# The end of a mixture-of-experts block, cut into finer pieces

## The edit

Five things change, nearly all of them behind the last weights. (1) The last transfer of weights is issued as two of 1 MB, and the second waits on a semaphore of its own (`last_in`) ahead of the second half of its products. (2) The copy of the down products is shared in every expert: ScalarE copies bank 5 (512 columns), VectorE bank 6; VectorE's loop over the middle groups is written out. (3) The eight last spreading products each have a bank, and none waits for an add. (4) Squares and gate products go by 512 columns, behind the add of those columns; all the gate products are on GpSimd; the eight partial sums of squares are folded by one more VectorE reduction. (5) The scaling and the stores are in five pieces, the last two of 512 columns.

```diff
+        OUT_PARTS = ((0, 0, HALF), (0, HALF, D), (1, 0, HALF), (1, HALF, HALF + CH), (1, HALF + CH, D))
@@ sync, load
+                if isinstance(use, int) and (s, use) == ring_at(E - 1)(11):
+                    sp.dma_start(expert_slot(s)[:, 0:2048].unsqueeze(1), src[:, :, 0:2048]).then_inc(landed[s], 16)
+                    sp.dma_start(expert_slot(s)[:, 2048:4096].unsqueeze(1), src[:, :, 2048:4096]).then_inc(last_in, 16)
+                else:
+                    sp.dma_start(expert_slot(s).unsqueeze(1), src).then_inc(landed[s], 16)
@@ gpsimd
-            pool.wait_ge(summed, n_extra * 8 + (8 * PAIRS - 4))
-            nc.gpsimd.tensor_tensor(y_gained[:, 0, :], Y[:, 0, :], Gt[:, 1, :], ALU.mult).then_inc(gained, 1)
+            for n in range(8):
+                t, cols = n // 4, slice(CH * (n % 4), CH * (n % 4) + CH)
+                pool.wait_ge(summed, n_extra * 8 + (8 * (PAIRS - 1) + n + 1))
+                nc.gpsimd.tensor_tensor(y_gained[:, t, cols], Y[:, t, cols], Gt[:, 1, cols], ALU.mult).then_inc(gained, 1)
@@ scalar, down_copy
-                    ins = nc.scalar.copy(down_s[rows, (1 - r) if swapped else r, :], flat[rows, 2560:3584])
+                    ins = nc.scalar.copy(down_s[rows, (1 - r) if swapped else r, 0:CH], ps[rows, 5, :])
@@ scalar, the end
-            for t in range(TT):
-                act.wait_ge(summed, n_extra * 8 + (8 * PAIRS - 4 + 4 * t))
-                nc.scalar.activation(av[:, t, :], Y[:, t, :], ACT.Square,
-                                     accum_out=stats[:, 68 + t:69 + t]).then_inc(out_square, 1)
+            for n in range(8):
+                t, cols = n // 4, slice(CH * (n % 4), CH * (n % 4) + CH)
+                act.wait_ge(summed, n_extra * 8 + (8 * (PAIRS - 1) + n + 1))
+                nc.scalar.activation(av[:, t, cols], Y[:, t, cols], ACT.Square,
+                                     accum_out=stats[:, 72 + n:73 + n]).then_inc(out_square, 1)
@@ vector
+            def down_copy(at, p, swapped):
+                wait_products(dve, at, DOWN)
+                at_least(dve, spread, p * 8)
+                for r in range(2):
+                    rows = slice(64 * r, 64 * r + 64)
+                    ins = V.tensor_copy(down_s[rows, (1 - r) if swapped else r, CH:2 * CH], ps[rows, 6, :])
+                ins.then_inc(down_ready2, 1)
...
-            with dve.Fori(1, GROUPS - 1) as g:
+            for g in range(1, GROUPS - 1):
@@ vector, the end
+            LAST_BANK = (2, 3, 0, 1, 4, 7, 5, 6)
             for n in range(8):
-                add(n_extra + (PAIRS - 1), n)
-            dve.wait_ge(summed, n_extra * 8 + 8 * PAIRS)
-            ch.link(V.tensor_tensor(y_gained[:, 1, :], Y[:, 1, :], Gt[:, 1, :], ALU.mult))
-            dve.wait_ge(gained, 1)
-            dve.wait_ge(out_square, TT)
+                t, col = n // 4, CH * (n % 4)
+                dve.wait_ge(spread, n_extra * 8 + (8 * (PAIRS - 1) + n + 1))
+                part = Y[:, t, col:col + CH]
+                V.tensor_tensor(part, part, ps[:, LAST_BANK[n], :], ALU.add).then_inc(summed, 1)
+            dve.wait_ge(out_square, 8)
+            ch.link(V.tensor_reduce(stats[:, 68:70], stats[:, 72:80].rearrange("p (t m) -> p t m", t=TT), AX.X, ALU.add))
             ch.link(rsqrt_mean(stats[:, 4:6], stats[:, 68:70], D))
+            for t, c0, c1 in OUT_PARTS:
+                dve.wait_ge(gained, 4 * t + c1 // CH)
+                V.scalar_tensor_tensor(Y[:, t, c0:c1], y_gained[:, t, c0:c1], stats[:, 4 + t:5 + t], hv[:, t, c0:c1],
+                                       ALU.mult, ALU.add).then_inc(out_ready, 1)
@@ tensor
+            def spread_last(p):
+                pe.wait_ge(wpickT_ready, p + 1)
+                pe.wait_ge(summed, p * 8)
+                for n in range(8):
+                    t, h, cc = n // 4, n % 4 // 2, CH * (n % 2)
+                    M.matmul(ps[:, LAST_BANK[n], :], wpickT[:, h, P * t:P * t + P], down_s[:, h, cc:cc + CH],
+                             start=True, stop=True).then_inc(spread, 1)
@@ tensor, down
+                        if j and isinstance(i, int) and (i, q) == (E - 1, 11):
+                            pe.wait_ge(last_in, 16)
@@ tensor, the end
             pe.wait_ge(down_ready, n_extra + E)
-            spread_pair(n_extra + (PAIRS - 1), range(8))
+            pe.wait_ge(down_ready2, n_extra + E)
+            spread_last(n_extra + (PAIRS - 1))
```

More of the change, by code:

```diff
@@ L182, in hybrid_block @@
         chunk_in = [sem(f"chunk_in{s}") for s in range(2)]
+        last_in = sem("last_in")
         bias_in, gainrow_in = sem("bias_in"), sem("gainrow_in")
@@ L216, in hybrid_block @@
         hidT_done, hidT_ready = sem("hidT_done"), sem("hidT_ready")
-        down_ready = sem("down_ready")
+        down_ready, down_ready2 = sem("down_ready"), sem("down_ready2")
         spread, summed = sem("spread"), sem("summed")
@@ L327, in load @@
                     sp.wait_ge(slot_free[s], use + FREED[s])
-                sp.dma_start(expert_slot(s).unsqueeze(1), src).then_inc(landed[s], 16)
+                if isinstance(use, int) and (s, use) == ring_at(E - 1)(11):
[3 more added lines that the diff above has]
+                    sp.dma_start(expert_slot(s).unsqueeze(1), src).then_inc(landed[s], 16)
             def load_expert(at, e):
@@ L346, in _ @@
                     load_expert(extra_at(j), e)
-            for t in range(TT):
[L348 to L352, removed]
+            for n, (t, c0, c1) in enumerate(OUT_PARTS):
+                sp.wait_ge(out_ready, n + 1)
+                sp.dma_start(out_d[:, t, c0:c1], Y[:, t, c0:c1]).then_inc(stored, 16)
+            sp.wait_ge(stored, 16 * len(OUT_PARTS))
         @block.gpsimd
@@ L1168, in group @@
                     expert(i, None if m % 2 or (first and m == 0) else p - 1, first)
+                    down_copy(ring_at(i), p, m % 2)
             picks(0, range(2), slot_id[:, 0, :])
@@ L1185, in _ @@
                     expert(j + E, j + (PAIRS - 1))
-            dve.wait_ge(summed, n_extra * 8 + 8 * (PAIRS - 1))
+                    down_copy(extra_at(j), j + PAIRS, False)
+            LAST_BANK = (2, 3, 0, 1, 4, 7, 5, 6)
             for n in range(8):
-                add(n_extra + (PAIRS - 1), n)
-            dve.wait_ge(summed, n_extra * 8 + 8 * PAIRS)
-            ch.link(V.tensor_tensor(y_gained[:, 1, :], Y[:, 1, :], Gt[:, 1, :], ALU.mult))
-            dve.wait_ge(gained, 1)
-            dve.wait_ge(out_square, TT)
-            ch.link(rsqrt_mean(stats[:, 4:6], stats[:, 68:70], D))
[L1195 to L1199, removed]
+                t, col = n // 4, CH * (n % 4)
[4 more added lines that the diff above has]
+            ch.link(V.tensor_reduce(stats[:, 68:70], stats[:, 72:80].rearrange("p (t m) -> p t m", t=TT), AX.X, ALU.add))
+            ch.link(rsqrt_mean(stats[:, 4:6], stats[:, 68:70], D))
+            for t, c0, c1 in OUT_PARTS:
+                dve.wait_ge(gained, 4 * t + c1 // CH)
+                V.scalar_tensor_tensor(Y[:, t, c0:c1], y_gained[:, t, c0:c1], stats[:, 4 + t:5 + t], hv[:, t, c0:c1],
+                                       ALU.mult, ALU.add).then_inc(out_ready, 1)
         @block.tensor
@@ L1549, in down @@
                 at_least(pe, down_ready, i)
+                at_least(pe, down_ready2, i)
                 for q in range(8, 12):
@@ L1575, in group @@
                             pe.wait_ge(down_ready, i)
+                            pe.wait_ge(down_ready2, i)
                             spread_pair(p - 1, range(4))
@@ L1617, in _ @@
                     pe.wait_ge(down_ready, j + E)
+                    pe.wait_ge(down_ready2, j + E)
                     spread_pair(j + (PAIRS - 1), range(4))
```

## What the kernel has to compute

```python
comb = ...                        # per token: weights of its two experts of one group
y = jnp.zeros_like(t)             # t: 256 x 2048
for g in range(N_GROUPS):         # 4 groups of 4 experts
    h_gate = jnp.einsum('td,edf->etf', t, w_gate[g])      # 2048 -> 1024
    h_up = jnp.einsum('td,edf->etf', t, w_up[g])
    hid = jax.nn.silu(h_gate) * h_up * comb[:, g].T[:, :, None]
    y = y + jnp.einsum('etf,efd->td', hid, w_down[g])     # 1024 -> 2048
...
h = h + gt2 * rms_norm(y, g_ffn_post)                     # rms over the 2048 columns
```

## Baseline

| what | before |
|---|---|
| time, median of 3 runs | 1417.43 us (1414.04 to 1417.6) |
| the profiled execution: time / its span | 1414.41 us / 1411.7 us |
| DMA, mean over the span | 397 GB/s |
| busy: PE / DVE / ACT / POOL | 1244.7 / 397.5 / 179.7 / 29.4 us |
| PE in the chain that ended last / DMA in it | 55% / 38% of the span |
| mean of one add of 128x512 from PSUM, DVE L1142 | 686 ns |
| mean of one ACT pass over 128x512 from PSUM, ACT L635 | 598 ns |
| mean of one PE matmul of the spreading, PE L1509 | 627 ns (128 of them, two to a product) |

### One profiled run, no edit

The page is one execution under the profiler, slowest core; times in us unless marked ns, Lnnn a source line. Parts: engine busy times, 40 slices in busy tenths (PEclk is TensorE's granted clock), DMA queues, the critical chain, the costliest instruction groups (busy, mean ns, idle before and its releaser), DMA issues.

```text
span 1411.7 us, 12113 instructions
## 1 busy us (share of the span) xinstructions
PE 1244.7 (88%) x5128; PEld 524.9 (37%) x5128; DVE 397.5 (28%) x757; ACT 179.7 (13%) x323; POOL 29.4 (2%) x76
## 2 busy tenths in 40 slices
PE   4999699899998999998997888999779799877974
PEld 3444255544445436334432222533223263222321
DVE  5565777868837100020010020001002001000104
ACT  3102023311013102001100000200000030000001
POOL 1001000000001000000000000000000000000001
PEclk9999989999999999999999999999999999999997
DMA  9999974888998899999999999999999999999992
GB/s 384 427 426 381 411 293 199 362 353 363 427 426 361 342 400 428 425 428 429 428 426 429 429 426 429 429 425 428 429 426 429 429 426 427 429 428 426 428 422 85
DMA packets 40999, 561.04 MB, mean 397 GB/s; under 512 B 5040, under 2 KB 5056, under 8 KB 6640
## 3 DMA queue, kind: packets, MB, share of 16 engines
q1 hardware_dynamic: 37456, 523.29, 87.9%
q0 software_dynamic: 3040, 36.88, 6.4%
q10 hardware_dynamic: 448, 0.08, 0.0%
HBM read 558.10 MB, written 2.10 MB: 397 GB/s over the span
## 4 chain that ended last, share of the span: by engine, by line
PE 55%; DMA 38%; DVE 5%; issue 1%; ACT 1%; SPq 0%; DVEq 0%; ACTq 0%
DMA ring<-in_w_up 16%; PE ps L1535 16%; PE ps L1309 12%; PE ps L1560 11%; DMA ring<-in_w_ada 8%; DMA ring<-in_w_gate 8%; PE ps L1482 5%; PE ps L1509 3%; DMA ring<-in_w_down 2%; DMA A<-in_w_up 2%; PE ps L1259 2%; PE ps L1496 1%; DVE ring L793 1%; PE ps L1280 1%; DMA ring<-in_w_gmlp 1%
## 5 line engine op out<-in xcount | busy, mean ns | idle before, releaser
L1535 PE MATMUL ps<-ring,X 128*64 128x512 f32 x1760 | 394.6, 596 | 68.0 <-DMA ring<-in_w_up 36.5
L1535 PEld LDWEIGHTS ps<-ring,X 128*64 128x64 f32 x1760 | 120.6, 137 | 336.8 <-issue 214.0
L1148 DVE TENSOR_TENSOR mod_rows<-mod_rows,ps 128x512 f32<-128x512 f32 x16 | 11.0, 688 | 788.3 <-ACT mod_rows L635 788.3
L1560 PE MATMUL ps<-ring,bias_rows 128*64 128x512 f32 x880 | 197.5, 600 | 8.1 <-DMA ring<-in_w_down 5.7
L1309 PE MATMUL ps<-ring,T 128*128 128x512 f32 x256 | 111.7, 595 | 1.5 <-DMA ring<-in_w_gmlp 1.5
L1309 PE MATMUL ps<-ring,A 128*128 128x512 f32 x256 | 110.9, 592 | 1.0 <-DVE A L897 1.0
L1560 PEld LDWEIGHTS ps<-ring,bias_rows 128*64 128x64 f32 x880 | 61.1, 137 | 132.5 <-issue 116.8
L793 DVE SCALAR_TENSOR_TENSOR ring<-ring,vec_cols 128x1024 f32<-128x1024 f32 x77 | 98.9, 1285 | 2.8
L1259 PE MATMUL ps<-ring,T 128*128 128x512 f32 x192 | 87.2, 605 | 1.3 <-ACT T L465 1.3
L1535 PE MATMUL ps<-A,X 128*64 128x512 f32 x288 | 68.8, 622 | 14.2 <-DMA A<-in_w_gate 6.7
L1309 PEld LDWEIGHTS ps<-ring,T 128*128 128x128 f32 x256 | 48.7, 192 | 62.7 <-issue 59.7
(11 more groups left out here) (247 smaller groups left out, 649.6 us busy)
## 6 DMA issues: line engine op xcount, KB each, us to landing
ring<-in_w_gate SPq DMA_DIRECT2D x55, 2048.0 KB, 27.8
ring<-in_w_up SPq DMA_DIRECT2D x55, 2048.0 KB, 26.7
ring<-in_w_down SPq DMA_DIRECT2D x55, 2048.0 KB, 30.5
ring<-in_w_ada SPq DMA_DIRECT2D x48, 2048.0 KB, 16.2
A<-in_w_gate SPq DMA_DIRECT2D x9, 2048.0 KB, 29.3
A<-in_w_up SPq DMA_DIRECT2D x9, 2048.0 KB, 23.9
A<-in_w_down SPq DMA_DIRECT2D x9, 2048.0 KB, 30.5
ring<-in_w_gmlp POOLq DMA_DIRECT2D x8, 2048.0 KB, 14.9
```

The costliest lines, as they stand in the source:

```text
L1535: ins = M.matmul(ps[64 * h:64 * h + 64, q % 2, :], xT[:, k, BLK * m:BLK * m + BLK], gate_up_slot(s)[:, j, CH * h:CH * h + CH], start=(k == ...
L1560: ins = M.matmul(ps[64 * r:64 * r + 64, 5 + cc, :], w, down_slot(s)[:, j, 1024 * h + CH * cc:1024 * h + CH * cc + CH], start=(k == 0), sto ...
```

## Forecast, written ahead of the run

Transfers set the pace until the last weights, then a serial chain without overlap bounds the end. Cuts of 1.8 + 0.6 + 0.8 + 1.9 + 0.3 = 5.4 us give about 1412.0 us, range 1408.8 to 1415.0 us.

## On the chip

The edit hardly moved the run time (-0.21%).

The changed kernel takes 1413.29 us (median of 21 runs, 1409.45 to 1415.91) against 1415.74 us for the kernel before (21 runs, 1413.96 to 1417.6): ratio 0.9979, 95% interval 0.9971 to 0.9988. It is faster by 2.45 us, clear of the noise but under 0.3%, where 5.4 us were forecast (from 1417.43 us, the median of the first three runs of the kernel before). The profiled execution has a span of 1409.1 us, 2.6 us less than 1411.7 us before. These two executions are no pair of medians: their times were 1410.88 and 1414.41 us, 3.53 us apart. A part of the gain lies outside the spans: the time was 1.7 to 1.9 us above the span in the 21 runs of the changed kernel, and 1.9 to 2.9 us (median 2.5) in the 28 further runs of the kernel before whose spans are on record. So of the 2.45 us about 1.8 lie inside the spans, by an estimate from these numbers.

A forecast was written before the change was run, and what follows sets the result against it.

The forecast's parts named there:

- Nothing overlaps behind the last weights: Kernel's end, after about 1382 us: stages stand one behind the other to 1411.7 us, so any cut comes off the time.
- Split transfer: Last weights: half of the 3.68 us of last down products runs before the last megabyte is in, 1.8 us off.
- Shared copy: Copy of the down sums behind the last products: shared by ScalarE and VectorE, 1.4 us for 2.0, 0.6 off.
- Spreading: Eight last spreading products, 9.21 us: 6.9 at full clock, 8.6 if the clock falls again; 0.8 us taken off.
- Gate product off VectorE: Behind the last add: VectorE's 2.93 us of gate product give way to a square and a reduction, 1.9 us off.
- Scaling and stores: Kernel's end: five scaling pieces cost some 0.15 us, the half-size last store gives back about 0.5; 0.3 us off.
- Nothing changes in the other experts: Ahead of the last weights: transfers set the pace, so the shared copies in the other experts should change nothing.
- the rival: VectorE's copies and written-out loop delay TensorE's feed, 0.7 us or more in each of 16 experts: about 1422 us; slower 0.04.

## Afterwards

### Why the prediction was right in its direction and twice too large

**The main cause.** The end of the kernel is a serial chain, and shortening it did make the kernel faster: in the traces its stages gave up 6.1 us. Two holds that the forecast had no term for took 3.5 us of that back. The larger: with all eight gate products on GpSimd until 1398.80 us, the first three Newton instructions of VectorE took 0.55, 1.19 and 1.18 us instead of 0.17 each, and the Newton steps 4.78 us instead of 2.37. With GpSimd stopped three pieces earlier they took 0.18 us each again, and the end, from the first product of the last-but-one transfer to the end of the span, went from 31.95 to 29.3 us. The smaller: TensorE's conditional jump over the block for additional experts takes 3.6 us, and now ends after the copies that used to cover it; with the block left out, the last spreading began 0.22 us after the copies and not 1.32, and the end was 30.8 us. With both gone it was 28.3 us, 3.6 us below the changed kernel in that end, and the kernel took 1408.06 us, ratio 0.9949. These kernels measure the holds and are none to use: stopping GpSimd leaves three of eight gate products out, and without the block additional experts cannot be served. The change as made brought 2.45 us, ratio 0.9979.

**The base, and luck in the forecast time.** The forecast of 1412.0 us was 5.4 us below 1417.43 us, the median of three runs; over 21 runs the kernel before took 1415.74 us. Taken from that, the same 5.4 us would have given 1410.3 us. That 1412.0 lies only 1.3 us from the measured 1413.29 us is in part the luck of a base that was 1.7 us too high: of the gain itself less than half came. The five stages that the forecast was added up from gave 5.95 us together in the traces; what it had wrong is what it left out, and the sizes of its terms beside that.

**Nothing overlaps behind the last weights, so what is taken from the chain comes off the time.** Right as a picture and too simple as arithmetic. The cuts came off, 6.1 us of them; the step that failed is that the chain was taken as all that could set the start of a stage or the length of an instruction. The jump was running in parallel, 1.1 us from its end to that of the copy in the kernel before, so only a part of what the earlier copy gave could be had.

**Split transfer, forecast 1.8 us off.** Right mechanism, 1.43 us measured: 8.54 us from the first product of the last-but-one transfer to the last product became 7.11 us. The forecast let half of the last products run before the last megabyte was in; but TensorE, busy with the transfer before, now runs through all 32 matmul instructions without a stop, so it is itself the limit there.

**Shared copy, forecast 0.6 us off.** The copy did shrink, 2.03 to 1.40 us, but that and part of the split transfer's gain were swallowed by the jump: 1.10 us lost ahead of the spreading. The forecast had no such term.

**Spreading, forecast 0.8 us off.** 2.07 us measured, 9.21 us to 7.14. The forecast had 6.9 us for eight products at full clock and 8.6 us if the clock fell for two of them; the second is 0.6 us off, not the 0.8 us that were put into the sum, and the first 2.3 us. What came was the first. The kernel before ran a part of this stage at the lower level of the clock (the third number from the end), and its later products at the upper one:

```profile
1390.00:1392.00 2.00, 2.00 (x3) 0.91 (x3) 0.69 (x1) 0.00 (x0) 0.00 (x0) 0.50 0.00 0
```

```profile
1393.55 0.69 DVE L1142 TENSOR_TENSOR T<-T,ps 128x512 f32<-128x512 f32 x1 [0.32 <-PE ps L1509]
...
1397.36 0.69 DVE L1142 TENSOR_TENSOR T<-T,ps 128x512 f32<-128x512 f32 x1 [0.32 <-PE ps L1509]
```

Its last five adds began 0.95 us apart, each behind a product; in the changed kernel the distance is 0.86 us. By an estimate from these rows about 0.7 us of the 2.07 came from the banks and 1.3 us from a clock that did not fall. The clock was 1.00 in all seven profiles taken with a bank for each product, after pauses of 1.65 to 2.77 us, and 0.71 and 0.72 over six microseconds in the one profile of the kernel before, after 2.30 us. So the length of the pause does not tell them apart. What else differs is that TensorE had worked 7.09 us without a stop ahead of the pause, where before it worked 3.65 us after an idle 1.20 us, and that its products no longer wait for adds. Which of these kept the clock up was not tested, and with one profile of the kernel before it is not shown that the fall is usual there. One fall in one trace was taken into the sum as a property of the stage.

**Gate product off VectorE, forecast 1.9 us off.** 2.01 us measured up to the start of the Newton steps, and 2.41 us given back in them. The prediction asked only whether GpSimd would finish before its results were needed; it did (1398.80 against 1400.62 us), but only because the steps were held: at 2.37 us they would have ended at 1398.21 us, ahead of GpSimd's last piece. It did not ask what GpSimd's running does to VectorE meanwhile. The Trainium skill, "SBUF — State Buffer", section "SBUF: two separate sides", says that VectorE and GpSimd share a pair of ports as an exclusive lock held for a whole instruction, and that VectorE takes it in a two-port mode or with two inputs in SBUF. The trace agrees with a hold by whole instructions: the three slow instructions end at 1396.39, 1397.61 and 1398.82 us, where GpSimd's pieces end (1396.36, 1397.58 and 1398.80), and VectorE's adds, with one input from PSUM, stayed at 0.69 us beside the same GpSimd work. In which mode the three ran is not seen in a trace. What the runs show is that they are slow beside GpSimd's work and fast without it. The kernel before has a place that fits, though no run tested it, and none put GpSimd's work under that kernel's Newton steps: VectorE's gate product, with both inputs in SBUF, took 2.92 us, and 0.77 us of that lay under GpSimd's last stretch (1398.08 to 1398.85 us), leaving 2.15 us for 2048 columns.

**Scaling and stores, forecast 0.3 us off.** 0.19 us slower within the span. The four or five stores move their 2.10 MB as one stream, DMA share 1.00 at 395 GB/s over four microseconds of the changed kernel, so they end when the stream ends, and a smaller last store does not bring that forward. This window of the changed kernel shows it:

```profile
1404.00:1408.00 4.00, 0.00 (x0) 0.00 (x0) 1.62 (x3) 0.00 (x0) 0.00 (x0) 0.50 1.00 395
```

Outside the span the changed kernel's time is about 0.6 us shorter (1.8 us above the span, 2.5 before). That no stage explains; whether the smaller last stores bring it was not tested.

**Nothing changes in the other experts, and the rival.** The rival was that VectorE's additional copies and its written-out loop cost 0.7 us or more in each of 16 experts, and the time came to about 1422 us. (16 times 0.7, less the 5.4 us, is rather 1423 us.) A cost of that size is excluded: the first product of the last-but-one transfer began at 1377.15, 1378.15 and 1378.79 us in three profiles of the changed kernel against 1377.31 us in the one before. A cost of about a microsecond is not: the end became 2.5 to 2.8 us shorter in the traces, and the spans, by their medians, only about 1.8 us.

**What stays open.** Runs of the changed kernel differ by up to 6.5 us, those of the kernel before by 3.6. In the profiles taken, the difference lies ahead of the end: two repeats of the changed kernel had ends of 31.65 and 31.7 us beside 31.95 us, with the last weights there 1.0 and 1.6 us later. Why they come later, and whether the runs above 1413 us differ in the same way, was not settled. This is presumably why the kernel with GpSimd stopped early gave only 1412.47 us in the median though its end is 2.7 us shorter, and the size of each cause rests on the traces, with the time of the kernel without both as their check. What fills the 3.6 us of the jump was not taken apart; only that it goes with the block was shown. The traces hold a hint: in each of the five profiles with the block the larger of the two queues that load instructions moved one packet of 0.02 MB about 1 us after the jump began (at 1384.0 us in the changed kernel), and a second one after its end, and in the three profiles without the block neither is there. A wait for code would fit; it is not shown.

### What to carry to other kernels

When a serial end is shortened, list for each stage everything that it waits for, with the times at which those are done, sequencer work such as counts read and jumps taken included; what a cut can give ends where the second latest of them is done. Work moved to GpSimd is not free because its result comes in time: look at which VectorE instructions run beside it, and keep short serial steps such as a reciprocal root clear of it. And a tail of stores that keeps the DMA queues full is shortened by starting it earlier; a smaller last piece brought nothing within the span.

### What the runs showed of the hardware

- Three `TENSOR_SCALAR` instructions of VectorE on two numbers per partition, with their input in SBUF, took 0.55, 1.19 and 1.18 us while GpSimd worked on 128x512 pieces, one each 1.23 us, and 0.18 us or less without it; so in five of five profiles with GpSimd running and in three of three without. A `TENSOR_REDUCE` of 128x8 took 0.16 us, and adds of 128x512 with one input from PSUM 0.69 us, beside the same GpSimd work.
- A conditional jump over a long block took TensorE's sequencer 3.3 to 3.7 us in five profiles; ScalarE's and VectorE's jumps over their own parts of it took 0.05 and 0.07 us in the changed kernel's execution. The Trainium skill, "Advanced Engine Details and Errata", section "Control Flow Timing", states about 108 ns for a compare-and-branch; ScalarE's took half of that here and TensorE's more than 30 times as long, and the measurement decides.
- The granted clock fell from 1.00 to 0.50 (1.2 GHz) within the spreading in the one profile of the kernel before, after a pause of 2.30 us (0.71 and 0.72 in the mean of two windows of 3 us), and stayed at 1.00 after pauses of 1.65 to 2.77 us in all seven others, where TensorE had worked 7.09 us without a stop ahead of the pause.
